# Twelve gate chunks as seven half products each, in a fused SSD, GLA and mLSTM step

**Trace summary.** The page is one execution under the profiler, slowest core; times in us unless marked ns, Lnnn a source line. Parts: engine busy times, 40 slices in busy tenths (PEclk is TensorE's granted clock), DMA queues, the critical chain, the costliest instruction groups (busy, mean ns, idle before and its releaser), DMA issues.

```text
span 1718.4 us, 29185 instructions
## 1 busy us (share of the span) xinstructions
PE 1678.6 (98%) x11296; PEld 1543.6 (90%) x11296; DVE 1013.3 (59%) x1860; ACT 638.7 (37%) x1306; POOL 87.2 (5%) x160
## 2 busy tenths in 40 slices
PE   5999999999999999999999999999999999999997
PEld 4879899878799997899998899999999999999996
DVE  3755357654565665344533434555567888888886
ACT  5433333333433332232434353232343443343342
POOL 0000000000222220000000000000010000000001
PEclk8999999999999999999999999999999999999999
DMA  9862333576433345845546865545331232233224
GB/s 344 295 238 75 106 120 111 163 219 199 142 126 108 132 154 194 257 144 162 163 152 214 268 204 190 164 138 169 108 114 50 74 91 82 86 87 96 77 74 159
DMA packets 237752, 259.79 MB, mean 151 GB/s; under 512 B 14791, under 2 KB 212871, under 8 KB 235568
## 3 DMA queue, kind: packets, MB, share of 16 engines
q1 hardware_dynamic: 213550, 228.88, 42.1%
q10 hardware_dynamic: 24066, 29.06, 4.9%
HBM read 196.73 MB, written 61.17 MB: 150 GB/s over the span
## 4 chain that ended last, share of the span: by engine, by line
PE 59%; issue 29%; PEld 3%; DMA 2%; DVE 2%; SPq 1%; ACT 1%; DVEq 1%; POOLq 0%; POOL 0%; ACTq 0%; PEldq 0%
PE pj_acc L478 10%; PE pj_acc L479 10%; PE pj_acc L480 10%; PE pj_acc L492 5%; PE pj_acc L494 5%; PE pj_acc L493 5%; PE mx L1944 2%; PE mx L1454 1%; PEld pj_acc L480 1%; PEld pj_acc L478 1%; PEld pj_acc L479 1%; DMA pj_raw<-in_w_in 1%; PE mx L2479 1%; PE mx L2424 1%; PE mx L2433 1%
## 5 line engine op out<-in xcount | busy, mean ns | idle before, releaser
L478 PE MATMUL pj_acc<-pj_act_hi,pj_lo 128*128 128x320 f32 x1176 | 380.7, 324 | 2.8 <-DVE pj_lo L397 1.7
L480 PE MATMUL pj_acc<-pj_act_hi,pj_hi 128*128 128x320 f32 x1176 | 363.4, 309 | 0.0
L479 PE MATMUL pj_acc<-pj_act_lo,pj_hi 128*128 128x320 f32 x1176 | 363.2, 309 | 0.0
L478 PEld LDWEIGHTS pj_acc<-pj_act_hi,pj_lo 128*128 128x128 f32 x1176 | 221.0, 188 | 25.6 <-issue 21.1
L479 PEld LDWEIGHTS pj_acc<-pj_act_lo,pj_hi 128*128 128x128 f32 x1176 | 221.1, 188 | 4.2 <-issue 3.6
L480 PEld LDWEIGHTS pj_acc<-pj_act_hi,pj_hi 128*128 128x128 f32 x1176 | 220.8, 188 | 0.0
L397 DVE TENSOR_TENSOR pj_lo<-pj_raw,pj_hi 128x1024 fp32r<-128x1024 f32 (+1 forms) x136 | 165.5, 1222 | 92.7 <-ACT pj_hi L388 88.6
L492 PE MATMUL pj_acc<-pj_lo,pj_act_hi 128*128 128x256 f32 (+1 forms) x560 | 190.5, 340 | 0.8 <-issue 0.3
L494 PE MATMUL pj_acc<-pj_hi,pj_act_hi 128*128 128x256 f32 (+1 forms) x560 | 184.8, 330 | 0.0
L493 PE MATMUL pj_acc<-pj_hi,pj_act_lo 128*128 128x256 f32 (+1 forms) x560 | 184.6, 330 | 0.0
L388 ACT ACTIVATE pj_hi<-pj_raw 128x1024 fp32r<-128x1024 f32 (+1 forms) x136 | 141.6, 1051 | 37.1 <-PE pj_acc L480 30.4
(11 more groups left out here) (437 smaller groups left out, 3233.9 us busy)
## 6 DMA issues: line engine op xcount, KB each, us to landing
pj_raw<-in_w_in SPq DMA_DIRECT2D x50, 1024.0 KB, 5.7
ar_w<-in_w_ada SPq DMA_DIRECT2D x16, 1024.0 KB, 7.1
pj_raw<-in_w_ffn_gate SPq DMA_DIRECT2D x22, 512.0 KB, 4.0
pj_raw<-in_w_ffn_up SPq DMA_DIRECT2D x22, 512.0 KB, 5.3
pj_raw<-in_w_ffn_down SPq DMA_DIRECT2D x11, 1024.0 KB, 5.0
hd_w<-in_w_ada SPq DMA_DIRECT2D x16, 512.0 KB, 11.9
pm<-pj_tm_out ACTq DMA_DIRECT2D x30, 256.0 KB, 2.0
pt<-pj_cm_out ACTq DMA_DIRECT2D x48, 160.0 KB, 1.8
```

The costliest lines, as they stand in the source:

```text
L478: nc.tensor.matmul(out, lo[:, k, col], ahi[:, k, tok], start=(k == 0), stop=False)
L479: nc.tensor.matmul(out, hi[:, k, col], alo[:, k, tok], start=False, stop=False)
L480: last = nc.tensor.matmul(out, hi[:, k, col], ahi[:, k, tok], start=False, stop=(k == KT - 1))
```

**Old kernel.**

| | before |
|---|---|
| time, median of 3 runs | 1720.15 us (1719.95 to 1720.89) |
| span of the profiled execution | 1718.4 us |
| PE busy | 1678.6 us (98%) |
| DVE busy | 1013.3 us (59%) |
| ACT busy | 638.7 us (37%) |
| POOL busy | 87.2 us (5%) |
| gate units, first to last eviction begun | 777.0 to 1033.1 us |

**Task.**

```python
(z, xbc, dt_raw, gq, gk, gv, gr, glr, mq, mk, mv, mi, mf, mo, br) = jnp.split(h @ p['w_in'], idx, axis=-1)
...
hm, (mc_new, mn_new, mm_new) = _mlstm_scan(q, k, v, ig, lf, mc0.astype(f32), mn0.astype(f32), mm0.astype(f32))
...
g = jax.nn.sigmoid(br + p['b_branch']).reshape(bsz, length, 3, D_MODEL)
merged = (g[:, :, 0] * (y_a @ p['w_br_ssd']) + g[:, :, 1] * (y_b @ p['w_br_gla'])
          + g[:, :, 2] * (y_c @ p['w_br_ml']))
return merged @ p['w_out'], (conv_new, ssd_new, gla_new, mc_new, mn_new, mm_new)
```

**Patch.** Each gate chunk becomes seven units of 12 matmuls (half the depth, 128 columns, 320 tokens) in place of four of 24. Four sums of weight quarters are made by VectorE for each chunk, and four sums of the activations once, ahead of the gates (`GateSums`). The units 0, 1, 3 open a PSUM bank; units 2, 4, 5, 6 add into what the bank holds. Three units in seven are also added to an earlier result by VectorE (`dve_gates`), with the tanh behind it on ScalarE; unit 6 has its tanh straight from the bank, and units 0, 2, 3 are copied. Rounded weights now lie in a ring of eight half-depth blocks. The activation sums need room: the mLSTM loses one of its buffers for the state, and shares others (`c_out` with `ct_b`, `junk` with `num`); the prompt's state is turned and stored in a step `prompt` of its own, before the last chunk. The mLSTM's steps are laid over the gate units up to 22 units before the merge (12 before), the merge's first steps over the rest.

```diff
+GATE_SLOT = (0, 0, 1, 2, 2, 1, 3)
+GATE_OUT = {1: (0, 0), 4: (1, 1), 5: (1, 0), 6: (0, 1)}
...
+        if self.chunks[n].how == "gates":
+            return self.gate_s1 if q == 4 else self.quarter(n, *((0, 0), (0, 1), (0, 0), (1, 0), None, (1, 1), (0, 1))[q])
...
+    def gate_sum(self, dve, n, q):
+
+        nc, X = self.nc, lambda i, l: self.quarter(n, i, l)
+        if q == 0:
+            dve.wait_ge(self.loaded[self.slot[n]], self.load_count[n])
+            if (n - 1, 4) in self.index:
+                dve.wait_ge(self.lo_done, self.index[n - 1, 4] + 1)
+            nc.vector.tensor_tensor(self.gate_s1, X(1, 0), X(1, 1), ALU.add).then_inc(self.gate_sums, 1)
+            dve.drain()
+            nc.vector.tensor_tensor(X(1, 0), X(0, 0), X(1, 0), ALU.subtract).then_inc(self.gate_sums, 1)
+        elif q == 1:
+            dve.drain()
+            nc.vector.tensor_tensor(X(0, 0), X(1, 1), X(1, 0), ALU.subtract).then_inc(self.gate_sums, 1)
+        elif q == 2:
+            dve.drain()
+            nc.vector.tensor_tensor(X(0, 1), X(0, 1), X(0, 0), ALU.subtract).then_inc(self.gate_sums, 1)
+
+    def multiply_gates(self, pe, u):
+
+        nc, (n, x) = self.nc, self.units[u]
+        out, (hi, lo) = self.out(u)[:, 0:HALF], self.acts(self.chunks[n])
+        whi, wlo = self.block(self.hi, n, x), self.block(self.lo, n, x)
+        part = {4: 0, 3: 1, 2: 2}.get(x)
+        if self.nth[u] < 7 and x >= 2 and x < 6:
+            pe.wait_ge(self.gate_t.t_lo_done, 4 if x == 5 else part + 1)
...
+        opens = x in (0, 1, 3)
+        for k in range(4):
+            nc.tensor.matmul(out, wlo[:, k], ahi[:, k], start=(opens and k == 0), stop=False, skip_group_check=True)
+            nc.tensor.matmul(out, whi[:, k], alo[:, k], start=False, stop=False, skip_group_check=True)
+            last = nc.tensor.matmul(out, whi[:, k], ahi[:, k], start=False, stop=(k == 3), skip_group_check=True)
+        last.then_inc(self.acc_full, 1)
+
+    def act_gates(self, act, u, acc, read):
+
+        nc, (n, x) = self.nc, self.units[u]
+        if x in (1, 4, 5):
+            return
+        out = self.cm_out[:, self.ring[u] % self.RING, :]
+        act.wait_ge(self.acc_full, u + 1)
+        self.ring_free(act, u)
+        if x == 6:
+            self.gate_tanh(u, out, acc).then_inc(read, 1)
+            return
+        if self.nth[u] == 0:
+            act.wait_ge(self.gate_t.t_lo_done, 4)
+        nc.scalar.activation(out, acc, ACT.Copy).then_inc(read, 1)
...
+    def act_gates_late(self, act, u):
+
+        if self.units[u][1] in (1, 4, 5):
+            out = self.cm_out[:, self.ring[u] % self.RING, :]
+            self.evicted(act, u)
+            self.gate_tanh(u, out, out).then_inc(self.gate_late, 1)
...
+    def dve_gates(self, dve, u, acc, read):
+
+        x = self.units[u][1]
+        if x in (1, 4, 5):
+            out = self.cm_out[:, self.ring[u] % self.RING, :]
+            self.evicted(dve, u - (3 if x == 5 else 1))
+            dve.wait_ge(self.acc_full, u + 1)
+            self.nc.vector.tensor_tensor(out, acc, out, ALU.add).then_inc(read, 1)
...
+class GateSums(Stage):
...
+    def dve(self, dve, step):
...
+        put = lambda out, a, b, op: nc.vector.tensor_tensor(out, a, b, op)
+        if k == 0:
+            put(one, h12, h11, ALU.subtract)
+            put(three, h22, h12, ALU.subtract)
+            dve.drain()
...
+        elif k == 5:
+            for j in range(3):
+                dve.wait_ge(self.t_hi_done, j + 1)
+                put(self.t_lo[:, j], self.raw[:, j], self.t_hi[:, j].bitcast(F32), ALU.subtract).then_inc(self.t_lo_done, 1)
+        else:
+            hi, lo = self.parts(0, 1)
+            dve.wait_ge(self.t_hi_done, 4)
+            put(lo, self.fourth[:], hi.bitcast(F32), ALU.subtract).then_inc(self.t_lo_done, 1)
...
-    proj.halved = range(u_br + 2, u_merge)
+    proj.halved = ()
...
-    weigh(plan, mlstm, mlstm.STEPS[split:], slots(u_br + 2, u_merge - 12))
-    lead(plan, merge, slots(u_merge - 12, u_merge - 9))
-    spread(plan, merge, merge.STEPS[:NT], slots(u_merge - 9, u_merge - 1))
+    weigh(plan, mlstm, mlstm.STEPS[split:], slots(u_br + 2, u_merge - 22))
+    lead(plan, merge, slots(u_merge - 22, u_merge - 17))
+    spread(plan, merge, merge.STEPS[:NT], slots(u_merge - 17, u_merge - 1))
+    for k, step in enumerate(sums.STEPS):
+        u = u_br - 1 if k == 6 else u_mo + 4 + k
...
-        self.c_b = m.sb("c_b", [P, 2, 4, 2, K])
+        self.c_b = m.sb("c_b", [P, 4, 2, K])
         self.ct_b = m.sb("ct_b", [P, 4, 2, V1])
-        self.c_out = m.sb("c_out", [P, H, 2, K])
+        self.c_out = self.ct_b[:].rearrange("p c a v -> p (c a v)")[:, 0:H * 2 * K].rearrange("p (h a k) -> p h a k", h=H, a=2)
```

More of the change, by code:

```diff
@@ L225, in __init__ @@
         self.n_units = units or (4 if kind == "CM" else NT)
+GATE_SLOT = (0, 0, 1, 2, 2, 1, 3)
+GATE_OUT = {1: (0, 0), 4: (1, 1), 5: (1, 0), 6: (0, 1)}
+GATE_UNIT = {out: x for x, out in GATE_OUT.items()}
+BLOCKS = ("wino", "down", "gates")
 class Projection:
@@ L234 @@
     TM = ("copy_tm", "silu_tm", "bias_tm")
-    CM = ("copy_cm", "gate_cm")
+    CM = ("copy_cm", "gates")
     OPENING = (2, 3)
@@ L299, in tabulate @@
         u_out = self.first[self.first_of("out")]
-        self.blocks, self.free_at, held, at = {}, {}, [None] * 8, None
+        self.blocks, self.free_at, self.place, held, at = {}, {}, [None] * N, [None] * 8, None
+        split_of = lambda j: [u for u in range(U) if any(i == j for i, q in self.splits[u])][-1]
         for n, c in enumerate(self.chunks):
@@ L317, in tabulate @@
                 at += at % 2 if c.how == "down" else 0
-                jobs = [(at + q,) for q in range(7)] if c.how == "wino" else [(at, at + 1), (at + 2, at + 3)]
-                self.loads[[u for u in range(U) if any(j == std[-2] for j, q in self.splits[u])][-1] + 1].append(n)
+                jobs = [(at + q,) for q in range(7)] if c.how != "down" else [(at, at + 1), (at + 2, at + 3)]
+                self.loads[split_of(std[-2]) + 1].append(n)
                 for q, own in enumerate(jobs):
@@ L330, in tabulate @@
                 continue
-            if len(std) >= 2:
+            if at is not None:
+                assert at % 4 == 0
+                self.place[n], at = at // 4 % 2, None
+                for q in range(2):
+                    free = max(held[4 * self.place[n] + 2 * q + k] for k in range(2)) + 1
+                    self.splits[free].append((n, q))
+                    self.free_at[n, q] = free
+            elif len(std) >= 2:
+                self.place[n] = 1 - self.place[std[-1]]
                 back = self.final[std[-2]] + 1
@@ L335, in tabulate @@
                 self.splits[back + (0 if both else 1)].append((n, 1))
[L336 to L341, removed]
+                self.free_at[n, 0] = back
+            else:
+                self.place[n] = len(std)
+                self.splits[0] += [(n, 0), (n, 1)] if std else []
+            if len(std) >= 4 and "gates" in (self.chunks[std[-2]].how, self.chunks[std[-4]].how):
+                self.loads[split_of(std[-2]) + 1].append(n)
+            elif len(std) >= 4:
+                self.loads[self.final[std[-4]] + 2].append(n)
+            elif len(std) >= 2:
+                self.loads[0].append(n)
             std.append(n)
@@ L423, in block_hi @@
             self.ffn.summed(act, n, q)
+        elif self.chunks[n].how == "gates" and q in (2, 3, 4, 6):
+            act.wait_ge(self.gate_sums, 4 * self.nth[self.first[n]] // 7 + {2: 3, 3: 2, 4: 1, 6: 4}[q])
         self.nc.scalar.activation(self.block(self.hi, n, q), self.block_source(n, q), ACT.Copy).then_inc(self.hi_done, 1)
@@ L429, in block_lo @@
             self.ffn.sum(dve, n, q)
+        elif self.chunks[n].how == "gates":
+            self.gate_sum(dve, n, q)
         dve.wait_ge(self.hi_done, self.index[n, q] + 1)
@@ new lines, in gate_tanh, with act_gates_store @@
+    def gate_tanh(self, u, out, src):
+        n, x = self.units[u]
+        b = self.chunks[n].dst // P + GATE_OUT[x][0]
+        return self.nc.scalar.activation(out, src, ACT.Tanh, bias=self.br_bias[:, b:b + 1], scale=0.5)
+    def act_gates_late(self, act, u):
[3 more added lines that the diff above has]
+            self.gate_tanh(u, out, out).then_inc(self.gate_late, 1)
+    def act_gates_store(self, act, u):
+        n, x = self.units[u]
+        if x not in GATE_OUT:
+            return
+        if x == 6:
+            self.evicted(act, u)
+        else:
+            act.wait_ge(self.gate_late, 3 * (self.nth[u] // 7) + {1: 1, 4: 2, 5: 3}[x])
+        (j, half), r = GATE_OUT[x], self.ring[u] % self.RING
+        row = self.chunks[n].dst + j * P
+        act.dma_start(self.gt[row:row + P, half * HALF:(half + 1) * HALF], self.cm_out[:, r, :]
+                      ).then_inc(self.cm_stored[r], 16)
@@ L2077, in sp @@
             sp.dma_start(self.n0[:], self.n_in).then_inc(E("late_in"), 16)
-            for it in range(2):
-                self.load_state(sp, it)
```

(94 more changed lines are left out.)

136 lines of the change are left out of this document (81 added, 55 removed).

**Estimate beforehand.** The prediction took TensorE to set the gate stage's time, busy 262.7 of 263 us. From 1720 us it took 20.8 for matmuls left out, added 8 for waits and 2 for the seam: about 1709 us, range 1698 to 1723.

**Outcome.** New time over old: 1.0029, so close to no change.

The changed kernel takes 1725.47 us (median of 7 runs, 1722.0 to 1726.98) against 1720.15 us: 1.0029 times the time before, 95% interval 1.002 to 1.0038. It is slower by some 5 us. The profiled executions differ by 6.3 us (1724.7 and 1718.4 us).

What follows compares the result with a forecast made beforehand.

Steps and rivals of the forecast that it cites:

- The gain, 20.8 us: Gate stage: 144 of 1152 gate matmuls left out at 0.144 us each, all on the path, worth 20.8 us.
- About 8 us of waits: Gate stage: TensorE waits for two banks, three evictions in seven being in VectorE's queue; about 8 us in all.
- VectorE's busy share, 85%: Gate stage: VectorE from 116 to about 206 us in 242, 85%; the FFN stretch's 79% leaves TensorE full.
- The burst that the prediction named: Gate stage: evictions stand in VectorE's queue behind mLSTM bursts such as four updates of 0.743 us.
- The rival of the prediction: Gate stage: VectorE never catches up, gaps of 30% of its 206 us (268 us); kernel about 1727 us; slower, chance 0.15.
- The seam, 1 to 2 us: Ahead of the gates: 14 activation sums at 1.5 us fit into VectorE's idle time, 1 to 2 us lost.

**Why the prediction was wrong.**

It forecast 1709 us (1698 to 1723); 1725.5 us were measured, and the time moved the other way.

**Main cause.** The change made VectorE a party to freeing the two PSUM banks of the gates: three units in seven now end with an addition by which VectorE reads the bank. That addition stands in the plan behind other steps of VectorE's, some of which wait for ScalarE or GpSimd, and TensorE waits meanwhile. TensorE's waits for a gate bank are 11.3 us of the 18.3 us that it is idle from the last units ahead of the gates to the merge, and two stretches at about half clock behind them cost some 3.4 us more. With ScalarE emptying all gate banks and every other step left in place, the kernel took 1711.4 us, 14.1 less than the changed kernel and 0.47% less than before; that kernel leaves out the 36 additions too, 17.5 us of VectorE's work, so it isn't of the order alone. With VectorE's work unchanged and only its waits for ScalarE and GpSimd moved out of the way of the additions, it took 1716.5 us, 8.9 less than the changed kernel and 3.6 less than before. So most of what the shorter products gain was given back as waits of TensorE for a bank.

**The gain, 20.8 us.** The prediction's first term was 144 matmuls left out at 0.144 us each. The count is right: 1008 gate matmuls in the trace after, 1152 before. The price was read from a stretch in which 80 of the 1151 matmuls were shorter ones; the timelines show one of the gates' size every 0.147 us. In the kernel in which ScalarE empties all gate banks, the gate stage runs at full clock and TensorE is busy for 242.4 us of it, before the change 261.3: the gain is there, some 18.9 us. In the changed kernel it is hidden: the gate stage took 263.5 us against 261.6, where 240.8 was expected. The shortest gate stage of any run was 248.8 us.

**"About 8 us of waits."** This is the step that failed. The cause was named in the prediction (two banks, short units, three evictions in seven behind bursts of other work), but its price was put down without a row that gave it. The gate stage alone has 16.0 us of idle time, and an estimated 5.1 us lost at half clock, where 8 us stood in the sum. The prediction compared VectorE's busy share, 85%, with a stretch where 79% did no harm. The share doesn't tell where TensorE waits: it came out lower than forecast (186 us busy in the 263 us stretch, 71%; a split or a sum of weights took 0.69 us, not 0.764), and the worst 63 us, with 10.5 us idle, are those in which VectorE is only 60% busy. What counts there is how late VectorE can be. By the count of matmuls, an estimate, an eviction before could be late by a unit of 24, 24 x 0.144 = 3.5 us, and was ScalarE's; VectorE waited 16.4 us for ScalarE in the merge's row steps (ScalarE makes the high part of a row, VectorE the rest), and TensorE was idle for 0.3 us in the whole stage. After, a unit lasts 1.7 us, and one such row step keeps VectorE for 3.25 us of waiting and 2.16 us of work before it comes to a sum, a split and the addition; TensorE stood still for 3.0 us. The burst that the prediction named, four mLSTM updates of 0.743 us, stands directly ahead of none of the three additions that TensorE waited for longest; the costly steps there are those in which VectorE waits for another engine.

**Load.** VectorE's added work matters as well, chiefly elsewhere. With three quarters of the weight sums left out, 19 us less work for VectorE, the kernel took 1717.9 us, 7.6 less. The gain at the front of the gate stage is clear from the trace (0.8 us idle in place of 4.4 between 777 and 877 us). There TensorE waited for VectorE in another way: matmuls of the mLSTM stood still for 3.2 us until VectorE, busy with sums and splits, had done its part of the mLSTM step. Most of the waits at the end stayed. With both edits together the kernel took 1711.9 us, so the two losses add for the most part. The rival of the prediction, VectorE never catching up, is thus half right: load counts, and 7.6 us against 8.9 is too close to say which is larger. But VectorE is idle for 40% of the worst stretch, so it does catch up, and that the rival's 1727 us came so close is in part luck.

**The seam, 1 to 2 us.** This is the stretch of the output gates' units just ahead of the gates, in which VectorE makes the sums of the activations. It cost 4 to 5. These sums were costed rightly (1.44 us each against 1.5), but they stand between VectorE's splits of the last weights ahead of the gates, in units of 2.8 us; TensorE waits 2.3 us for a split at 739 us and then runs at about half clock. With waits moved and weight sums left out as above, the kernel took 1711.9 us; with six of the activation sums' operations cut short besides, it took 1706.6, and the seam 61.7 us in place of 65.3. Merely moving these sums to other units of the changed kernel gave 1725.4 us, no gain: the wait came back as one of 4.6 us at the first gate unit.

**The clock.** The sum had no term for it. Behind four of the waits the granted clock fell to a mean of 0.52 to 0.63 over 3.5 to 4.6 us, an estimated 6.7 us in all.

**What stays open.** The sum of what went missing is 20.8 us of expected gain and 6.3 us lost in the profiled executions, 27.1 us. Idle time and half clock make 18.3 + 6.7 = 25.0 of them; 2 us are not assigned, though a gain of 18.9 in place of 20.8 us would fill most of that. How far more banks for the gates would help wasn't tried, and whether the 8.9 us come from the merge's row steps or from the mLSTM's last step, which were moved together, wasn't told apart.

The Trainium skill, in "Perfetto Trace Analysis", section "Optimizing Tensor Performance", asks that matmul groups rotate through PSUM banks so that emptying one overlaps the next group. This trace agrees in kind: the gates rotate through two, and a reader that first waits 3.3 us and works 2.2 us at another step stops TensorE for 3.0 us.

**What to carry to other kernels.**

Shorter products shorten the time in which a bank must be emptied, and a sum that another engine finishes from the bank puts that engine's steps into TensorE's path. Price it by the longest step that can stand ahead of the eviction on that engine, its waits for other engines included, and not by the engine's busy share alone. A wait of an engine that nobody waits for is free only until something is hung behind it: list such waits before giving the engine a new duty, and move them behind the new duty. Work laid ahead of a stage isn't free because the engine is half idle there; look at what the same queue must deliver between its pieces.

**What the runs showed of the hardware.**

Behind four waits of TensorE of 1.9 to 3.0 us in the changed kernel the clock fell: granted 0.52 to 0.63 over the next 3.5 to 4.6 us, about 1.7 us lost each time by estimate. But the length of the wait alone doesn't decide it here. Behind waits of 2.5 and 2.2 us at 988 and 994 us the clock stayed at 1.00, and in the kernel where ScalarE frees all gate banks the wait of 2.3 us ahead of the gates left it at 1.00, where the changed kernel shows 0.93 over the same 25 us. That stretch where ScalarE frees all banks:

```profile
722.00:747.00 25.00, 22.72 (x160) 21.05 (x159) 21.18 (x31) 12.29 (x16) 0.00 (x0) 1.00 0.59 184
```

The Trainium skill, "TensorE: Matmul & The Clock Gate", section "Part 1: The HAM clock gate", says that the throttled state is the default, that activity releases it, and lists two states of this clock gate, 1.2 and 2.4 GHz. The values here, down to 0.52 over stretches that begin just behind a wait and full between them, agree with that.
